# Two steps of VectorE trade places in the expert search: low split first, transpose second

## The chip, the cores and the metric

The kernel runs on one core of one Trainium2 chip. The metric is the device time of one execution in microseconds (us); the number compared is the median over several executions. The profile is of one further execution.

## The reference, cut to what matters

One inference step of a hybrid encoder: 512 prompt frames and 32 sample frames of width 1024 go through attention, an mLSTM branch, a merge, and then a product-key retrieval of single-neuron experts (PEER). Only that last part is touched here. Each frame scores 2 x 128 sub-keys for each of 8 heads, takes the best 16 pairs per head, and sums 128 experts out of 16384:

```
s = einsum('nhpd,hpkd->nhpk', q, sub_keys)          # then top 16 of each side, top 16 of the sums
u = expert_u[eidx]                                   # 128 rows of 1024 per frame
vv = expert_v[eidx]
act = gelu(einsum('nhkd,nd->nhk', u, xb), approximate=False)
out = einsum('nhk,nhkd->nd', g * act, vv)
```

## The kernel before, in words

For most frames the kernel does not gather expert rows. It multiplies the whole table `peer_u` with 416 frames (function `search`), stores the gelu of the product, and later multiplies with the whole table `peer_v` (function `experts`), weighted by a dense routing matrix that is built during the search. The other 128 (frame, head group) slots gather their rows by indirect DMA.

The search has 129 steps, written out by hand in the same order on every engine (function `steps`), with semaphores between engines and one in-order queue on each. Tile n is 128 experts by 1024. For a tile, this happens:

- SyncE loads it (`hidden.load`, L1436) into one of three slots of `u_nat`. For tiles 0 to 29 it comes already turned; from tile 30 on it is raw, in four DMAs (L1251). Step n issues the load of tile n + 3, which waits until tile n has been transposed (raw tiles), and then the store of the gelu of tile n - 1, which waits for that gelu.
- VectorE transposes raw tiles (`hidden.transpose`, L1454) into one of two slots of `u_turned`: in step n it turns tile n + 2, waiting for its DMA and for the low split of tile n.
- ScalarE makes the high part (`hidden.split_high`, L1464): in step n for tile n + 1, waiting for the transpose and for the product of tile n - 1, whose buffer it takes.
- VectorE (for tiles 2 to 29 GpSimd, L1485) makes the low part, u minus its high part (`hidden.split_low`, L1480): in step n for tile n + 1, waiting for the high part of that tile.
- TensorE multiplies (`hidden.product`, L1493, 24 matmuls of 128x128 by 416 columns), waiting for the low part; ScalarE takes the gelu (L1501).

Beside this chain, the same steps hold the rest of the work. VectorE, after its two operations on tiles, runs pieces of the top-16 sorts (L1910 to L1996), in some steps a batch of routing rows (L1684), and one or two dot products of gathered rows (`gathered.dot`, L1377), which wait for the indirect DMA of their row. GpSimd in each step issues the indirect DMAs (`gathered.fetch`, L1362), each of which waits for the dot product that frees one of three row buffers, and then writes four routing rows (`first_rows`, L1684) in about half of the steps. ScalarE writes the other factor of the routing batch, and in some steps all of it (L1831, L1837, L1864, L1875), and copies the routed result out (L1871). TensorE, after the product of step n, multiplies the routing batches of step n - 1 (`route`, L1802, four small matmuls a batch) and waits there for GpSimd's rows. The class `Plan` sets by fixed costs in which step each piece stands; it does not depend on the order inside a VectorE step.

Of the kernel before, what the change touches and what calls it, by code (L numbers as in the profile page):

```python
# [14 lines left out]
P = 128  # L15
# [1626 lines left out]
def search(nc, k, hold, hidden, gathered, peer_v):  # L1642
# [35 lines left out]
    def first_rows(eng, b, ready):  # L1678

        eng.wait_ge(pick_out, turns(plan.turned_for(b)))  # L1680
        after(eng, routed, b - AREAS + 1)
        for f in range(FEW):
            c = plan.column(b) + f
            ins = eng.tensor_scalar(first[:, b % AREAS, f, :], iota[:, :], chosen[:, 0, c:c + 1], chosen[:, 2, c:c + 1], ALU.is_equal, ALU.mult)  # L1684
        ins.then_inc(ready, 1)
# [21 lines left out]
    with nc.Block() as block:  # L1707
# [189 lines left out]
        def _(dve):  # L1897
# [109 lines left out]
            pieces = sorts()  # L2007

            def step(n):
                if n + 2 < P:  # L2010
                    hidden.transpose(dve, n + 2)
                if n + 1 < P and not hidden.on_pool(n + 1):
                    hidden.split_low(dve, n + 1)
                for _ in range(plan.sort.get(n, 0)):
                    next(pieces)
                for b in plan.routing.get(n, []):
                    if b in plan.on_vector:
                        first_rows(dve, b, vector_first_ready)
                for m in plan.dots.get(n, []):
                    gathered.dot(dve, m)  # L2020
            steps(dve, step)
            assert next(pieces, 0) == 0
            gathered.weigh(dve)
# [214 lines left out]
```

## Time and profile before

| | |
|---|---|
| runs | 1967.46, 1969.74, 1973.33 us; median 1969.74 us |
| profiled execution | 1967.85 us |
| span of its instructions | 1966.0 us |
| PE (matmul) busy | 1889.6 us, 96% |
| DVE (VectorE) busy | 1372.4 us, 70% |
| ACT (ScalarE) busy | 873.9 us, 44% |
| POOL (GpSimd) busy | 855.0 us, 43% |

The span runs from the first to the last instruction; the profiled execution's own time is 1.85 us more. PE is the matmul side of TensorE, PEld its weight loads, which overlap matmuls. The search is the stretch from 643 to 1367 us: the products of line 1493 start at 642.9 and the last one starts at 1367.0. The share of busy time is a mean over stages with different limits, so it has to be read by stage.

### The profile page before, as it was taken

The page shows a single profiled execution, that of the slowest core. Times are in us where ns is not written, and L with a number is a line of the kernel's source. Part 1 is how long each engine was busy: PE and PEld are TensorE (multiplying, and loading weights), DVE is VectorE, ACT ScalarE, POOL GpSimd, SP SyncE. Part 2 cuts the span into 40 slices and gives each one's busy share as a digit, 9 for nine tenths or more (in the row PEclk, how much of TensorE's full clock was granted, in tenths as well). Part 3 has the DMA queues.
Part 4 walks back from the last instruction along what each step waited for, and adds up shares of the span by engine and source line. Part 5 has one row for each costly group of instructions (what it writes and reads, how often), then busy time and mean ns, then how long its engine had stood idle before and what let it go on. Part 6 is the DMA issues. An engine that isn't in the chain of part 4 may idle for free. (4 is left out here: it accounts for less than half of the span.)

```text
span 1966.0 us, 32250 instructions
## 1 busy us (share of the span) xinstructions
PE 1889.6 (96%) x11529; PEld 1799.4 (92%) x11529; DVE 1372.4 (70%) x2645; ACT 873.9 (44%) x1839; POOL 855.0 (43%) x670
## 2 busy tenths in 40 slices
PE   7999999998989999998999999999999999999998
PEld 6988878887979998998998999999999999999997
DVE  3125746666541898899999877776677777777775
ACT  4021122234131437688888778763333333333333
POOL 4425323331114359699798875751122222222210
PEclk8999999999989999999999999999999999999999
DMA  7632189887711445999999999999799999999982
GB/s 174 117 98 77 53 211 282 270 259 255 179 54 23 137 149 173 278 285 282 289 294 279 283 303 315 320 294 327 257 339 337 352 330 341 350 333 344 351 298 93
DMA packets 325954, 481.08 MB, mean 245 GB/s; under 512 B 37628, under 2 KB 250108, under 8 KB 322468
## 3 DMA queue, kind: packets, MB, share of 16 engines
q1 hardware_dynamic: 287724, 341.63, 56.7%
q0 software_dynamic: 36864, 134.23, 21.2%
q10 hardware_dynamic: 1208, 3.16, 0.4%
q8 instruction: 92, 1.51, 0.3%
q14 instruction: 66, 0.54, 0.1%
HBM read 393.81 MB, written 83.97 MB: 243 GB/s over the span
## 5 line engine op out<-in xcount | busy, mean ns | idle before, releaser
L1493 PE MATMUL ps<-x_high,split_high 128*128 128x416 f32 x1024 | 371.5, 363 | 7.7 <-DVE split_low L1480 5.1
L1493 PE MATMUL ps<-x_high,split_low 128*128 128x416 f32 x1024 | 362.3, 354 | 0.0
L1493 PE MATMUL ps<-x_low,split_high 128*128 128x416 f32 x1024 | 360.5, 352 | 0.0
L2140 PE MATMUL ps<-hid_high,split_high 128*128 128x416 f32 x1024 | 358.9, 350 | 1.5 <-PEq L1707 1.5
L2140 PE MATMUL ps<-hid_low,split_high 128*128 128x416 f32 x1024 | 358.8, 350 | 0.0
L2140 PE MATMUL ps<-hid_high,split_low 128*128 128x416 f32 x1024 | 358.7, 350 | 0.0
L1362 POOL DMA_INDIRECT gathered_rows<-in_peer_v_dram,gathered_index x128 | 135.6, 1059 | 416.9 <-DVE gathered_acc L1399 342.4
L2083 ACT CAST split_high<-area 128x1024 fp32r<-128x1024 f32 x127 | 133.3, 1049 | 383.5 <-PE ps L2140 382.7
L1684 POOL TENSOR_SCALAR area<-iota_row,chosen 128x128 f32<-128x128 f32 x240 | 291.4, 1220 | 2.2
L2111 DVE TENSOR_TENSOR split_low<-area,split_high 128x1024 fp32r<-128x1024 f32 x127 | 155.6, 1225 | 134.4 <-ACT split_high L2083 134.4
L1362 POOL DMA_INDIRECT gathered_rows<-in_peer_u_dram,gathered_index x128 | 152.5, 1192 | 137.7 <-DVE gathered_rows L1377 102.1
L1493 PEld LDWEIGHTS ps<-x_high,split_high 128*128 128x128 f32 x1024 | 193.9, 189 | 14.2 <-DVE split_low L1480 7.4
L1493 PEld LDWEIGHTS ps<-x_low,split_high 128*128 128x128 f32 x1024 | 194.3, 190 | 2.5
L2140 PEld LDWEIGHTS ps<-hid_high,split_high 128*128 128x128 f32 x1024 | 192.2, 188 | 3.4 <-issue 1.8
L1493 PEld LDWEIGHTS ps<-x_high,split_low 128*128 128x128 f32 x1024 | 193.2, 189 | 2.2
L2140 PEld LDWEIGHTS ps<-hid_high,split_low 128*128 128x128 f32 x1024 | 192.2, 188 | 1.7
L2140 PEld LDWEIGHTS ps<-hid_low,split_high 128*128 128x128 f32 x1024 | 192.3, 188 | 1.5
L1377 DVE SCALAR_TENSOR_TENSOR gathered_rows<-gathered_rows,gathered_x 128x1024 f32<-128x1024 f32 x128 | 161.9, 1277 | 42.6 <-DMA gathered_rows<-in_peer_u_dram,gathered_index 41.3
L393 PE MATMUL ps<-xnT_high,w_high 128*128 128x272 f32 x576 | 173.4, 301 | 1.0 <-ACT mk_nat L592 1.0
L393 PE MATMUL ps<-xnT_high,w_low 128*128 128x272 f32 x576 | 167.0, 290 | 0.0
L393 PE MATMUL ps<-xnT_low,w_high 128*128 128x272 f32 x576 | 166.6, 289 | 0.0
L1399 DVE SCALAR_TENSOR_TENSOR gathered_acc<-gathered_rows,gathered_weight,gathered_acc 128x1024 f32<-128x1024 f32 x125 | 160.0, 1280 | 2.0
(293 smaller groups left out, 3789.2 us busy)
## 6 DMA issues: line engine op xcount, KB each, us to landing
area<-in_peer_v_dram SPq DMA_DIRECT2D x128, 512.0 KB, 5.6
u_nat<-in_peer_u_dram SPq DMA_DIRECT2D x392, 128.0 KB
routing<-dense SPq DMA_DIRECT2D x26, 1024.0 KB, 6.7
area<-hidden SPq DMA_DIRECT2D x128, 208.0 KB, 7.4
hidden<-gelu_out SPq DMA_DIRECT2D x124, 208.0 KB, 4.6
w_raw<-in_w_in_dram SPq DMA_DIRECT2D x44, 512.0 KB, 6.0
mv_nat<-in_peer_u_dram SPq DMA_DIRECT2D x120, 128.0 KB, 3.6
u_nat<-turned_u SPq DMA_DIRECT2D x30, 512.0 KB
```

The source lines that it names most:

```text
L393: ins = nc.tensor.matmul(pe_out, a(kk), b(kk), start=(kk == 0 and p == 0), stop=(kk == KD - 1 and p == 2))
L1362: self.nc.gpsimd.indirect_dma_start(self.rows[:, m % RING, :], None, table[0], bass.IndirectOffsetOnAxis(ap=self.index[:, m % ALL:m % ALL ...
L1377: self.nc.vector.scalar_tensor_tensor(out=row, in0=row, scalar=1.0, in1=self.x[:, self.part(m), :], op0=ALU.mult, op1=ALU.mult, accum_out= ...
L1399: ins = self.nc.vector.scalar_tensor_tensor(out=acc, in0=row, scalar=w, in1=acc, op0=ALU.mult, op1=ALU.add)
L1493: ins = self.nc.tensor.matmul(self.k.ps[:, b, 0:N], w[:, b, kk, :], x[:, kk, 0:N], start=(kk == 0 and p == 0), stop=(kk == KD - 1 and p == 2))
L1684: ins = eng.tensor_scalar(first[:, b % AREAS, f, :], iota[:, :], chosen[:, 0, c:c + 1], chosen[:, 2, c:c + 1], ALU.is_equal, ALU.mult)
L2083: nc.scalar.copy(v_high[:, n % 2, :], v_nat[:, n % V, :]).then_inc(v_high_done, 1)
L2111: nc.vector.tensor_tensor(v_low[:, n % 2, :], v_nat[:, n % V, :], v_high[:, n % 2, :], ALU.subtract).then_inc(v_low_done, 1)
L2140: ins = nc.tensor.matmul(ps[:, kk, 0:N], v[:, b, kk * P:(kk + 1) * P], h[:, b, :], start=(n == 0 and p == 0), stop=(n == P - 1 and p == 2))
```

## The change

In a step of the search, VectorE's two operations on tiles trade places. Before, step n transposed tile n + 2 and then made the low part of tile n + 1; now it makes the low part of tile n + 1 first and transposes tile n + 2 second. Everything behind the two stays in its order, on VectorE and on the other engines. Steps 0 to 28 hold at most one of the two and stay as they are: the first transpose inside the search is in step 28, and VectorE makes the low parts of tile 1 (step 0) and of tiles 30 to 127 (steps 29 to 126).

```diff
             def step(n):
+                if n + 1 < P and not hidden.on_pool(n + 1):
+                    hidden.split_low(dve, n + 1)
                 if n + 2 < P:
                     hidden.transpose(dve, n + 2)
-                if n + 1 < P and not hidden.on_pool(n + 1):
-                    hidden.split_low(dve, n + 1)
                 for _ in range(plan.sort.get(n, 0)):
                     next(pieces)
```

## Rows read from the trace of the kernel before

**Rows 1.** One window: length, busy us (count) of each engine, PEclk, DMA share, GB/s.

```profile
794.00:1078.00 284.00, 272.80 (x1596) 265.11 (x1595) 266.44 (x631) 230.91 (x550) 235.09 (x193) 0.99 0.97 289
```

**Rows 2.** Waits inside the search: who waited for whom, us in total, times, longest.

```profile
POOL gathered_rows L1362 <- DVE gathered_rows L1377: 107.0, 41, 7.8
...
DVE split_low L1480 <- ACT split_high L1464: 40.7, 32, 3.7
PEld ps L1802 <- POOL area L1684: 19.8, 12, 4.1
...
DVE u_turned L1454 <- DMA u_nat<-in_peer_u_dram: 17.2, 13, 3.6
...
PEld ps L1493 <- DVE split_low L1480: 7.4, 9, 1.8
```

**Rows 3.** Groups by line, VectorE: busy, mean ns, then idle before and releaser.

```profile
L1454 DVE STREAM_TRANSPOSE u_turned<-u_nat 128x1024 uint32<-128x1024 uint32 x98 | 121.5, 1239 | 17.3 <-DMA u_nat<-in_peer_u_dram 17.2
```

**Rows 4.** Timeline of TensorE weight loads: start, length, then [idle before <- releaser].

```profile
1191.65 1.05 PEld L1802 LDWEIGHTS ps<-area 128*128 128x128 f32 x8
...
1197.09 1.05 PEld L1802 LDWEIGHTS ps<-area 128*128 128x128 f32 x8
```

**Rows 5.** Timelines of DVE, POOL and PEld around a stall of TensorE at 929.

```profile
907.65 1.24 DVE L1454 STREAM_TRANSPOSE u_turned<-u_nat 128x1024 uint32<-128x1024 uint32 x1
...
911.99 1.27 DVE L1480 TENSOR_TENSOR split_low<-u_turned,split_high 128x1024 fp32r<-128x1024 f32 x1 [3.10 <-ACT split_high L1464]
...
916.75 1.32 DVE L1377 SCALAR_TENSOR_TENSOR gathered_rows<-gathered_rows,gathered_x 128x1024 f32<-128x1024 f32 x1
...
918.87 1.24 POOL L1362 DMA_INDIRECT gathered_rows<-in_peer_u_dram,gathered_index  x1 [1.54 <-DVE gathered_rows L1377]
...
929.12 1.78 PEld L1802 LDWEIGHTS ps<-area 128*128 128x128 f32 x8 [2.95 <-POOL area L1684]
```

**Rows 6.** PEld timelines at three more such stalls.

```profile
1021.33 0.97 PEld L1802 LDWEIGHTS ps<-area 128*128 128x128 f32 x8 [1.27 <-POOL area L1684]
...
1083.52 1.78 PEld L1802 LDWEIGHTS ps<-area 128*128 128x128 f32 x8 [4.12 <-POOL area L1684]
...
1294.54 3.23 PEld L1802 LDWEIGHTS ps<-area 128*128 128x128 f32 x16 [2.83 <-POOL area L1684]
```

**Rows 7.** DVE and PEld, a late stretch that begins at a wait for ScalarE.

```profile
1059.57 1.23 DVE L1480 TENSOR_TENSOR split_low<-u_turned,split_high 128x1024 fp32r<-128x1024 f32 x1 [1.93 <-ACT split_high L1464]
...
1073.71 1.18 DVE L1480 TENSOR_TENSOR split_low<-u_turned,split_high 128x1024 fp32r<-128x1024 f32 x1
...
1074.94 0.19 PEld L1493 LDWEIGHTS ps<-x_high,split_high 128*128 128x128 f32 x1 [0.75 <-DVE split_low L1480]
```

**Rows 8.** DVE and PEld, a late stretch that begins at a gathered row.

```profile
799.11 1.23 DVE L1377 SCALAR_TENSOR_TENSOR gathered_rows<-gathered_rows,gathered_x 128x1024 f32<-128x1024 f32 x1 [2.01 <-DMA gathered_rows<-in_peer_u_dram,gathered_index]
...
813.28 1.18 DVE L1480 TENSOR_TENSOR split_low<-u_turned,split_high 128x1024 fp32r<-128x1024 f32 x1
...
814.51 0.19 PEld L1493 LDWEIGHTS ps<-x_high,split_high 128*128 128x128 f32 x1 [1.77 <-DVE split_low L1480]
```

**Rows 9.** Timelines of DVE and PEld where a transpose waits for its tile.

```profile
1279.25 1.25 DVE L1454 STREAM_TRANSPOSE u_turned<-u_nat 128x1024 uint32<-128x1024 uint32 x1 [1.62 <-DMA u_nat<-in_peer_u_dram]
...
1341.76 1.25 DVE L1454 STREAM_TRANSPOSE u_turned<-u_nat 128x1024 uint32<-128x1024 uint32 x1 [3.59 <-DMA u_nat<-in_peer_u_dram]
...
1342.93 1.18 DVE L1480 TENSOR_TENSOR split_low<-u_turned,split_high 128x1024 fp32r<-128x1024 f32 x1
...
1344.16 0.19 PEld L1493 LDWEIGHTS ps<-x_high,split_high 128*128 128x128 f32 x1 [1.17 <-DVE split_low L1480]
...
1348.96 0.19 PEld L1493 LDWEIGHTS ps<-x_high,split_high 128*128 128x128 f32 x1 [0.31 <-DVE split_low L1480]
```

**Rows 10.** Line 1684 on POOL: ns min/median/max.

```profile
L1684 POOL TENSOR_SCALAR area<-iota_row,chosen x240: 783/797/3824, 742.0 to 1309.5; 128x128 f32<-128x128 f32 x120
```

**Rows 11.** Groups by line, the same line on POOL: busy, mean ns, idle before.

```profile
L1684 POOL TENSOR_SCALAR area<-iota_row,chosen 128x128 f32<-128x128 f32 x240 | 291.4, 1220 | 2.2
```

## The prediction, made before the changed kernel ran

> **What bounds the kernel now.** I read the busy shares by stage, then the waits, then timelines around the places where TensorE stands still. In the stage where the change acts, from tile 30 on, TensorE's matmuls are busy 272.8 of 284 us while VectorE is busy 266.4, ScalarE 230.9 and GpSimd 235.1 [rows 1]. The reader is to see four engines almost full at once: TensorE sets the pace, and VectorE is hardly behind. In a quiet step the routing loads of TensorE come at 1191.65 and 1197.09, so a step with one routing batch takes 5.44 us [rows 4], and it cannot be shorter whatever VectorE does. Gain or loss can only sit where TensorE leaves this pace.
>
> The waits inside the search say where that is [rows 2]. TensorE's weight loads wait 19.8 us for GpSimd's routing rows, in 12 places, and 7.4 us for VectorE's low part, in 9 places. VectorE itself waits 40.7 us for ScalarE's high part in 32 places and 17.2 us for the tile's DMA in 13. GpSimd waits 107.0 us for VectorE's dot products, which free its row buffers. So VectorE reaches TensorE by two roads: the low part, directly, and the dot products, by way of GpSimd's queue. The change moves the two roads in opposite senses.
>
> **The change, part by part.** Nothing is added or removed: each step from 29 on holds one transpose and one low split as before, and the same semaphores. The quantity that moves is the start-to-start time of a transpose and the operation behind it, 1.17 us (1341.76 to 1342.93 in [rows 9]; the length itself is 1239 ns in the mean [rows 3], and operations overlap a little). Call it T. What T is worth depends on what VectorE last waited for. I call that the head of a stretch, because behind it VectorE runs without a gap until its next wait.
>
> Head is the wait for ScalarE's high part. Before, the transpose ran inside that wait: it starts at 907.65, VectorE then idles 3.10 us, and the low split starts at 911.99 [rows 5]. After, VectorE waits the same time for the high part with nothing done, makes the low part at the same moment, and only then turns the next tile. Low parts don't move: from one to the next there is still a transpose, a low split and the other work. But sorts, routing rows and dot products of that step come T later, and stay T later until the next head of another kind. A late stretch with such a head begins at 1059.57 and ends in the wait of 0.75 us for the low part at 1074.94 [rows 7]; this wait is not cured.
>
> Head is a gathered row, inside the dot product. The dot at 799.11 waited 2.01 us for its row [rows 8]. Behind it stood transpose, then low split; now it is the low split first. All low parts of the stretch come T earlier and the dot products stay where they are. Here the wait of 1.77 us before 814.51 goes down by T, to 0.6.
>
> Head is the tile's DMA, inside the transpose. At 1341.76 the transpose had waited 3.59 us, with the low split of a tile that was long ready queued behind it, and TensorE lost 1.17 us and then 0.31 us [rows 9]. Now the low split goes ahead of the wait, and both losses vanish: 1.48 us. What is late next is nothing of VectorE's: the product starts when the one before it is through. The work behind the transpose comes T earlier too, because the low split was done inside the wait. That holds at 1279.25, where 1.62 us were waited [rows 9].
>
> Now the sum. A gain of TensorE is swallowed at its next wait for GpSimd, if GpSimd's own head hasn't moved; a loss there stays. So I follow the waits for GpSimd.
>
> At 929.12 TensorE waits 2.95 us for rows that GpSimd wrote behind the fetch at 918.87, which waited 1.54 us for the dot at 916.75, whose head is the wait for ScalarE at 911.99 [rows 5]. All of it comes T later: +1.17. At 1021.33 (1.27 us) GpSimd had run without waiting from a fetch whose dot product again stood behind a wait for ScalarE: +1.17. At 1083.52 (4.12 us) the head is the one at 1059.57 [rows 6, 7]: +1.17. At 1294.54 (2.83 us) [rows 6] the head is the DMA wait of 1279.25: -1.17. What TensorE gains at 808 to 832 and at 1231 lies ahead of such waits and is swallowed: 0. The end of the search gives -1.48, and nothing stands behind it to swallow it, since the first product of the next stage waits for the last one of the search. Sum: 3 x 1.17 - 1.17 - 1.48 = +0.86 us.
>
> Two costs are taken at nothing. First, SyncE and ScalarE. SyncE's next load of a raw tile waits for a transpose, and this comes up to 2 T = 2.3 us later; but its queue also waits in each step for the gelu of the product two tiles behind, which comes later than the transpose in a quiet step. If that cover is gone, tile DMAs land up to 2.3 us later; VectorE's transposes then wait, with the low part already made, and TensorE feels it only one step on, with 5.44 us to spare. ScalarE's high split waits for the transpose and for a product; where VectorE is late, the transpose becomes the later one. I treat this as a rival.
>
> Second, GpSimd's own speed. Its routing row takes 797 ns at the median and up to 3824 [rows 10], and 1220 in the mean [rows 11]: VectorE's operations slow it, and the order of these changes. Both signs are possible. Bound: the excess of 0.42 us per row (1220 less 797), one row of each step moved from a slow to a quiet neighbour or back, over some 12 steps in which GpSimd runs without a wait ahead of such a place: 5 us either way. I take 0, because per step the same VectorE operations run, and keep both ends.
>
> The Trainium skill, SBUF — State Buffer, section Who interferes with whom, says that a VectorE instruction with two SBUF inputs contends with a GpSimd instruction that reads SBUF, and one with a single input outside the 2-port modes does not. The low split is of the first kind and the transpose of the second. Before, GpSimd's fetch ran beside the transpose and its rows beside the low split; now it is the fetch beside the low split and the first row beside the transpose. By that rule alone the rows would come sooner, and the sum would be negative; the spread from 783 to 3824 ns agrees that neighbours matter but not that this pair does. It is in the second rival.
>
> The profiled execution took 1967.85 us (1966.0 of span and 1.85 around it). With +0.86 it is 1968.7; the median of the runs is 1.89 us above that execution, so I forecast 1970.6.
>
> **The rivals.** Forecast, T cancels: 1970.6, own range 1967 to 1975.
>
> Slower, by dot products and GpSimd. All heads that matter are waits for ScalarE, so each of the 12 places where TensorE waits for GpSimd [rows 2] grows by T, also those that now end just in time. For: 32 waits for ScalarE against 13 for DMA [rows 2], and the delay adds up, since a later TensorE makes later high parts. Against: the places that I followed don't all have that head. Twelve times 1.17 is +14.0; I price it at eight places, +9.4, so 1979.1. It decides from six places on (5.9 us, 0.3%).
>
> Faster, by low parts and GpSimd's rows. All 7.4 us of waits for the low part go [rows 2], and GpSimd, with its rows beside transposes, gives back what would swallow them. For: the losses at 1344 and 1349 surely go [rows 9]. Against: of the 7.4 us, 1.48 go for sure, and the 0.75 of [rows 7] stays. Price: 1969.7 - 7.4 = 1962.3.
>
> Slower, because ScalarE is held. In a late stretch the transpose ends up to 2.3 us later than now, and ScalarE's queue (gelu, routing factors) stands behind the high split that waits for it. It has 284 - 230.9 = 53.1 us free over about 50 steps, 1.1 a step [rows 1]; if ten late steps each run over by that, +11, 1981. For: ScalarE is 81% busy. Against: TensorE needs these results only a step later.
>
> **How the numbers follow.** The forecast 0.57, slower by GpSimd 0.18, faster 0.20, slower by ScalarE 0.05. A measurement of this kernel can tell about 0.3%, 5.9 us, from no change. The forecast lies wholly within that, so same is 0.57, faster 0.20, slower 0.23. The range must reach into both sides: from near the faster case, 1963, to the eight-place case, 1979.
>
> **What would show it.** Idle time of VectorE before the low split should grow, from 40.7 us to about 70 (32 waits, T less than fully each), and its wait for the tile's DMA should fall from 17.2 us to under 5. TensorE's wait for the low part should fall from 7.4 us to about 2, without a wait near 1344. Its wait for GpSimd should grow by 3 to 6 us. The transposes should show starts right behind low splits. I am wrong if TensorE's wait for GpSimd moves by more than 8 us either way, or if ScalarE shows waits for the transpose that delay the gelu.

## The result, and the profile after

The changed kernel takes 1977.01 us (median of 20 runs, 1971.06 to 1983.06) against 1970.70 us of the kernel before (20 runs, 1960.96 to 1977.63). The ratio is 1.0041, with a 95% interval of 1.0031 to 1.0050: slower by 0.41%, 6.3 us, where +0.86 us was forecast. It is inside the stated range of 1963 to 1979, but the likeliest case, no difference beyond 0.3%, did not come; the first rival did, slower by way of GpSimd, priced at 1979.1. Its working was not right in all points either: the experiments show a second cause that it does not name, slower rows on GpSimd.

The profiled execution took 1976.86 us, with a span of 1975.0 us, 9.0 more than before; the medians are 6.3 us apart, so some of the 9.0 is the difference of two single executions. Where do the 9.0 us arise? The first view is line 1493 by source: its weight loads, with minimum, median and maximum in ns and the first and last start in us, first of the kernel before, then of the changed one.

```profile
L1493 PEld LDWEIGHTS ps<-x_high,split_high x1024: 186/188/333, 642.9 to 1366.5; 128*128 128x128 f32 x171
```

```profile
L1493 PEld LDWEIGHTS ps<-x_high,split_high x1024: 186/188/333, 643.7 to 1374.3; 128*128 128x128 f32 x171
```

The products start 0.8 us later, which no change of the search can cause, and end 7.8 us later: 7.0 us arise inside the search. By the product of 814.51 the changed kernel has made up the 0.8 us (see below), and it loses everything after that. The length of a load is the same, 188 ns at the median. So TensorE isn't slower, it waits more. The waits inside the search of the changed kernel, with the same columns as [rows 2]:

```profile
POOL gathered_rows L1362 <- DVE gathered_rows L1377: 124.9, 45, 6.0
...
DVE split_low L1480 <- ACT split_high L1464: 53.1, 44, 5.1
...
PEld ps L1802 <- POOL area L1684: 30.9, 20, 3.9
...
ACT split_high L1464 <- DVE u_turned L1454: 11.5, 12, 2.5
...
DVE u_turned L1454 <- DMA u_nat<-in_peer_u_dram: 4.3, 5, 1.9
...
PEld ps L1493 <- DVE split_low L1480: 3.4, 4, 1.8
```

Against [rows 2] the reader is to see three things. The two waits that the change could cure did shrink: for the low part from 7.4 to 3.4 us, for the tile's DMA from 17.2 to 4.3. VectorE's idle time before the low split grew from 40.7 to 53.1 us, since the transpose no longer fills it. And TensorE's wait for GpSimd's routing rows grew from 19.8 us in 12 places to 30.9 in 20. The sum of the two waits of TensorE, 27.2 us before and 34.3 after, moved by 7.1 us, which is the 7.0 us of the search. ScalarE, which waited 0.3 us for transposes before, now waits 11.5 us.

How much of this would another execution show? The kernel swap_from119 (below) has the old order in every step up to 118, and its profile is in effect a second one of the old order:

```profile
DVE split_low L1480 <- ACT split_high L1464: 21.6, 21, 3.2
PEld ps L1802 <- POOL area L1684: 20.9, 17, 3.1
```

The total wait for GpSimd repeats (19.8 and 20.9 us), and so does its growth: a kernel with the new order up to step 78 (swap_to78) shows 29.0 us. The number of places does not repeat (12 and 17), nor does VectorE's idle time before the low split (40.7 and 21.6). That this idle time grows with the new order is seen in the pairs of kernels below too (32.9 to 60.1 us and 16.8 to 38.4); by how much here can't be read from one profile.

At the place of [rows 5] the dot product comes later as forecast. These are timelines of DVE, POOL and PEld of the changed kernel:

```profile
917.95 1.32 DVE L1480 TENSOR_TENSOR split_low<-u_turned,split_high 128x1024 fp32r<-128x1024 f32 x1 [5.06 <-ACT split_high L1464]
919.20 1.23 DVE L1454 STREAM_TRANSPOSE u_turned<-u_nat 128x1024 uint32<-128x1024 uint32 x1
...
923.89 1.22 DVE L1377 SCALAR_TENSOR_TENSOR gathered_rows<-gathered_rows,gathered_x 128x1024 f32<-128x1024 f32 x1
...
925.93 1.24 POOL L1362 DMA_INDIRECT gathered_rows<-in_peer_u_dram,gathered_index  x1 [3.73 <-DVE gathered_rows L1377]
...
936.27 1.78 PEld L1802 LDWEIGHTS ps<-area 128*128 128x128 f32 x8 [3.85 <-POOL area L1684]
```

From the low split to the dot product it was 4.76 us in [rows 5] (911.99 to 916.75) and is 5.94 now (917.95 to 923.89), 1.18 more, since the transpose stands between them. TensorE's wait for the rows grew from 2.95 to 3.85 us, 0.90 where 1.17 was forecast.

### The profile page after: what moved, and what is told of

The parts are those of the page before. It is cut to its first block and busy times, and to the rows that moved or that the text cites. A ratio compares the mean times of both kernels' runs of the same rounds, so it can differ in the third digit from the quotient of the medians.

```text
span 1975.0 us, 32250 instructions
## 1 busy us (share of the span) xinstructions
PE 1890.6 (96%) x11529; PEld 1798.9 (91%) x11529; DVE 1375.7 (70%) x2645; ACT 875.4 (44%) x1839; POOL 854.5 (43%) x670
## 3 DMA queue, kind: packets, MB, share of 16 engines
q0 software_dynamic: 36864, 134.23, 20.9%
## 5 line engine op out<-in xcount | busy, mean ns | idle before, releaser
L1377 DVE SCALAR_TENSOR_TENSOR gathered_rows<-gathered_rows,gathered_x 128x1024 f32<-128x1024 f32 x128 | 164.2, 1294 | 46.3 <-DMA gathered_rows<-in_peer_u_dram,gathered_index 44.9
```

What stands on the lines that cost most here:

```text
L1377: self.nc.vector.scalar_tensor_tensor(out=row, in0=row, scalar=1.0, in1=self.x[:, self.part(m), :], op0=ALU.mult, op1=ALU.mult, accum_out= ...
```

## The experiments

Eleven kernels ran. Each has runs of the kernel before on the same chip beside it, and ratios are to those; kernels that ran together share them.

**GpSimd relieved, old and new order.** In both kernels GpSimd writes one of its four routing rows per batch and leaves out the other three, so the routed result lacks them:

```diff
-        for f in range(FEW):
+        for f in range(FEW if ready is not first_ready else 1):
```

> The kernel before, with GpSimd writing only one of the four routing rows of each of its batches; the other three rows hold old values, so the routed result is wrong by that and GpSimd has about 60 x 3 rows less to write. Theory (the swap's loss goes through GpSimd's rows): TensorE's 19.8 us of waits for those rows go, so 1948 to 1955 us; this is the base for the next run. The rival (a later transpose holds ScalarE or the tile loads) says the same of this kernel.

> The changed kernel with the same three of four GpSimd rows left out. Theory: with GpSimd never late there is nothing that turns later dot products into a wait of TensorE, and only the earlier low parts are left, so 2 to 7 us below light_before. Rival (a later transpose holds ScalarE's queue or the tile loads): 4 to 8 us above light_before, as the change was in full.

Measured: 1956.07 us in the old order (ratio 0.9930, 0.9910 to 0.9950) and 1950.64 in the new one (0.9905, 0.9886 to 0.9925). The first is just above its range of 1948 to 1955, the second inside its range. With GpSimd never late (neither kernel shows a wait of TensorE for it), the swap gains 5.4 us instead of losing 6.3. The two intervals just overlap, but of the 36 pairs of one run of each kernel the new order is the faster in 35. The first waits are of light_before, the second of light_after:

```profile
PEld ps L1493 <- DVE split_low L1480: 17.7, 15, 3.3
```

```profile
PEld ps L1493 <- DVE split_low L1480: 9.1, 11, 2.0
...
DVE u_turned L1454 <- DMA u_nat<-in_peer_u_dram: 6.2, 5, 3.0
```

The gain is in the wait for the low part, 17.7 to 9.1 us. In light_after ScalarE waits more for the transpose (16.0 us, against 1.9 in light_before) than in the changed kernel (11.5 us), and yet the swap gains. So a later transpose of this size does not explain the loss, and the loss goes through GpSimd.

**The swap in a part of the steps.** The order was made to depend on the step, `if n < 79:`, `if n >= 79:`, `if n >= 119:` and `if 29 <= n < 37:` (shown here for the first, against the kernel before; the comment is not in the kernels)

```diff
-                if n + 2 < P:
-                    hidden.transpose(dve, n + 2)
-                if n + 1 < P and not hidden.on_pool(n + 1):
-                    hidden.split_low(dve, n + 1)
+                if n < 79:                              # or one of the other conditions
+                    if n + 1 < P and not hidden.on_pool(n + 1):
+                        hidden.split_low(dve, n + 1)
+                if n + 2 < P:
+                    hidden.transpose(dve, n + 2)
+                if not (n < 79):
+                    if n + 1 < P and not hidden.on_pool(n + 1):
+                        hidden.split_low(dve, n + 1)
```

> The two operations swapped in steps 0 to 78 alone, the old order from step 79. Theory: the loss sits where VectorE runs its sorts and GpSimd's rows end TensorE's waits, so TensorE enters step 79 some 9 us late, as in the changed kernel, and nothing is won back: 1977 to 1981 us, at or above the changed kernel's 1977.0. Rival (the loss comes from tile loads and the late steps): within 3 us of 1970.7.

> Old order up to step 78, swapped from step 79 on, where every step of VectorE has idle time. Theory: only gains of low parts behind late tile loads, some of them swallowed by GpSimd: 1967 to 1971 us. Rival (loss spread over all steps): 1973 to 1976.

> Swapped only from step 119 on, where no routing batch is left to swallow a gain. Theory: the 1.48 us of waits for the low part of tiles 123 and 124 go, so 1.5 us below the kernel before, about 1969.2, unless the next stage begins with another wait. Rival: no difference, because the start of the next stage waits for the routing data and not for the last product.

> Swapped only in steps 29 to 36, a stretch whose head is a gathered row, so that the dot products are not later. In the prediction this was worth 0 at the end. In the changed kernel TensorE waited 1.37 and 2.12 us for GpSimd there, while GpSimd's rows took longer beside the low split. If slower rows are the cause, both waits show here too and TensorE leaves step 36 some 2 to 3 us late, 1971 to 1974 us; if they came from the changed kernel's other differences, they are absent and the time is within 1.5 us of the kernel before.

Measured against 1970.51 us of the kernel before: 1980.15 with the swap up to step 78 (ratio 1.0048, 1.0030 to 1.0066), 1968.57 from step 79 (0.9986, 0.9970 to 1.0002), 1970.56 from step 119 (0.9999, 0.9984 to 1.0014), and 1972.69 in steps 29 to 36 alone (1.0017, 1.0001 to 1.0034). The two halves, +9.6 and -1.9 us, add up to +7.7, which agrees with the +6.3 of the whole, since each half is known to some 3 us either way. The loss sits where VectorE has its sorts; where it has idle time in every step there is a small gain, whose interval just holds zero.

The last of the four hits a step of the prediction. In steps 29 to 36 the head is a gathered row, dot products are not later, and I had counted nothing. TensorE's loads of routing batches there, in that kernel:

```profile
827.62 0.97 PEld L1802 LDWEIGHTS ps<-area 128*128 128x128 f32 x8 [1.38 <-POOL area L1684]
...
835.11 1.50 PEld L1802 LDWEIGHTS ps<-area 128*128 128x128 f32 x8 [2.12 <-POOL area L1684]
```

The changed kernel waits 1.37 and 2.12 us at the same two batches; the kernel before waited only at the second, 0.43 us. The cause is on GpSimd. Its timeline in the kernel before, then in swap_29_36 (the changed kernel has the same lengths, 4.98 and 6.25):

```profile
818.60 0.94 POOL L1362 DMA_INDIRECT gathered_rows<-in_peer_u_dram,gathered_index  x1 [3.32 <-DVE gathered_rows L1377]
819.59 4.16 POOL L1684 TENSOR_SCALAR area<-iota_row,chosen 128x128 f32<-128x128 f32 x4
823.91 1.03 POOL L1362 DMA_INDIRECT gathered_rows<-in_peer_u_dram,gathered_index  x1 [0.16 <-issue]
824.98 5.46 POOL L1684 TENSOR_SCALAR area<-iota_row,chosen 128x128 f32<-128x128 f32 x4
```

```profile
821.37 1.17 POOL L1362 DMA_INDIRECT gathered_rows<-in_peer_u_dram,gathered_index  x1 [4.36 <-DVE gathered_rows L1377]
822.58 5.00 POOL L1684 TENSOR_SCALAR area<-iota_row,chosen 128x128 f32<-128x128 f32 x4
827.74 1.03 POOL L1362 DMA_INDIRECT gathered_rows<-in_peer_u_dram,gathered_index  x1 [0.17 <-issue]
828.81 6.25 POOL L1684 TENSOR_SCALAR area<-iota_row,chosen 128x128 f32<-128x128 f32 x4
```

From the fetch to the end of the second batch it is 11.84 us before (818.60 to 830.44) and 13.69 now (821.37 to 835.06): the same instructions take 1.85 us more. VectorE beside them, first in the kernel before, then in swap_29_36:

```profile
821.69 1.39 DVE L1377 SCALAR_TENSOR_TENSOR gathered_rows<-gathered_rows,gathered_x 128x1024 f32<-128x1024 f32 x1
...
823.01 1.23 DVE L1454 STREAM_TRANSPOSE u_turned<-u_nat 128x1024 uint32<-128x1024 uint32 x1
...
829.78 1.24 DVE L1454 STREAM_TRANSPOSE u_turned<-u_nat 128x1024 uint32<-128x1024 uint32 x1
```

```profile
824.45 1.40 DVE L1377 SCALAR_TENSOR_TENSOR gathered_rows<-gathered_rows,gathered_x 128x1024 f32<-128x1024 f32 x1
...
825.78 1.22 DVE L1480 TENSOR_TENSOR split_low<-u_turned,split_high 128x1024 fp32r<-128x1024 f32 x1
...
832.56 1.22 DVE L1480 TENSOR_TENSOR split_low<-u_turned,split_high 128x1024 fp32r<-128x1024 f32 x1
```

Each batch of rows lasts until past the next dot product. Before, what followed that dot product was a transpose, and the batches ended beside it, at 823.75 and 830.44. Now the low split follows it and falls into the batch: 5.00 us for 4.16, and 6.25 for 5.46. The fetch, which starts just behind a dot product, took 1.17 us for 0.94.

**GpSimd's rows beside VectorE's operations.** Appended to the kernel before, 24 rows beside 40 VectorE operations of each pattern (T transpose, L low split, D dot product, S eight maxima of a sort). Cut to the loop over the patterns:

```diff
+    for pattern in ("", "T", "L", "D", "DL", "TLSD", "LTSD", "S"):
+        with nc.Block() as block:
+            @block.vector
+            def _(dve, first=steps):
+                ...
+                    ops[pattern[i % len(pattern)]](i // len(pattern) % 2).then_inc(step_done, 1)
+            @block.gpsimd
+            def _(pool, first=rows):
+                ...
+                    nc.gpsimd.tensor_scalar(row_out[:, i, :], row_in[:, :], row_at[:, 0:1], row_at[:, 1:2], ALU.is_equal, ALU.mult)
```

> The kernel before with eight patterns appended at its end, each 24 of GpSimd's routing rows beside 40 VectorE operations: none, transposes, low splits, dot products, dot and low split in turn, the old step order with a piece of sort, the new one, sorts alone. The time is that of the kernel before plus some 400 us and says nothing; the rows' mean length is read. Expected: 0.80 us alone and beside transposes and sorts; longer beside low splits and dots. If a dot followed at once by a low split is worse than either alone, over 1.3 us a row; the two step orders, run in a ring, within 10% of each other, which would put the effect on where GpSimd's rows begin and not on the order itself.

The busy time of those rows by stretch, one line per pattern in the order of the list: window, its length, busy us of POOL (rows), granted clock of TensorE, DMA share and rate.

```profile
1974.80:1993.40 18.60, 18.59 (x24) 0.50 0.00 0
1994.10:2012.70 18.60, 18.57 (x24) 0.50 0.00 0
2039.60:2094.60 55.00, 54.97 (x24) 0.50 0.00 0
2095.10:2150.40 55.30, 55.28 (x24) 0.50 0.00 0
2150.80:2206.00 55.20, 55.16 (x24) 0.50 0.00 0
2206.40:2234.90 28.50, 28.49 (x24) 0.50 0.00 0
2256.30:2285.10 28.80, 28.77 (x24) 0.50 0.00 0
2306.30:2324.90 18.60, 18.56 (x24) 0.50 0.00 0
```

A row takes 0.77 us alone, beside transposes and beside sorts. Beside low splits, dot products or the two in turn the 24 rows take 55 us, but VectorE's 40 operations end after 46.7 us, and the last rows run alone. So the length of a row beside them has to be read while they run (minimum, median and maximum in ns, of the rows beside low splits):

```profile
L2260 POOL TENSOR_SCALAR row_out<-row_in,row_at x14: 1404/3511/3919, 2039.6 to 2085.5; 128x128 f32<-128x128 f32 x14
```

It is 3.5 us, four and a half times as long as alone, or three VectorE operations to one row; beside dot products it is 3.53 and beside the two in turn 3.52 us. The Trainium skill, SBUF — State Buffer, section Who interferes with whom, gives the rule, that two SBUF inputs on VectorE contend with a GpSimd instruction that reads SBUF and that one input, outside the 2-port modes, does not; here the measurement agrees with both halves of it. A dot followed at once by a low split is no worse than either alone, so that part of my guess falls. And the two step orders, run in a ring, take 28.5 and 28.8 us, 1% apart. In the mean the order costs GpSimd's rows nothing. What is left is where in VectorE's step GpSimd's work stands, and in the kernel that is not free: a fetch waits for a dot product, the rows queue behind the fetch, and the batch ends behind the next dot product, where a transpose used to be and the low split is now. The timeline shows this at two batches; that it is so at the others is not shown.

**Rows ahead of fetches on GpSimd, old and new order.** If rows that stand behind a fetch are the cause, by coming late or by being slow, it helps to free them from the fetch:

```diff
-                for m in plan.fetch.get(n, []):
-                    gathered.fetch(pool, m)
                 for b in plan.routing.get(n, []):
                     if b not in plan.on_vector and b not in plan.on_scalar:
                         first_rows(pool, b, first_ready)
+                for m in plan.fetch.get(n, []):
+                    gathered.fetch(pool, m)
```

> The kernel before, with GpSimd writing the routing rows of a step ahead of that step's fetches, so that a row no longer queues behind a fetch that waits for a dot product of the same step. Theory: part of TensorE's 19.8 us of waits for rows goes, but fetches and gathered rows come 4 to 8 us later in the saturated steps and VectorE waits for them: 1962 to 1975 us. It is the base for the next run.

> The changed kernel with the same order on GpSimd. If the loss of the change comes from rows queued behind fetches that wait for later dot products, most of the 6.3 us goes: within 2.5 us of rows_first_before. If it comes from GpSimd's rows being slower beside the new order of VectorE, it stays: 5 to 7 us above rows_first_before.

Measured against 1969.59 us: 1968.35 in the old order (ratio 0.9992, 0.9978 to 1.0006), and 1966.59 in the new one (0.9975, 0.9963 to 0.9986). The loss of 6.3 us is gone, and the new order is 1.8 us ahead (the two intervals overlap, so that much alone isn't shown). Waits of rows_first_after inside the search:

```profile
PEld ps L1493 <- DVE split_low L1480: 18.4, 17, 2.1
...
PEld ps L1802 <- POOL area L1684: 3.9, 3, 2.3
...
PEld ps L2140 <- DVE split_low L2028: 3.3, 1, 3.3
```

TensorE's wait for GpSimd's rows is down from 30.9 to 3.9 us; part of it comes back as a wait for the low part (18.4 us instead of 3.4). The reason is probably that fetches are later now and VectorE's dot products wait longer for gathered rows (50.2 us against 44.9). In the base, rows_first_before, the same two waits are 2.4 and 21.1 us: the swap now adds 1.5 us to the first and takes 2.7 from the second. ScalarE waits 36.0 us for transposes in rows_first_after and 3.8 in the base, and again the swap loses nothing by it. What is left is 0.25% below the kernel before, the only kernel with all its rows that is faster than it beyond the interval.

**Dot products ahead of the sorts, old and new order.** The dots were moved behind the low split:

```diff
-                for m in plan.dots.get(n, []):        # at the end of the step
-                    gathered.dot(dve, m)
...
+                for m in plan.dots.get(n, []):        # right behind hidden.split_low(dve, n + 1)
+                    gathered.dot(dve, m)
```

> The kernel before (transpose, low split), with the dot products moved ahead of sorts and routing rows inside a VectorE step. Theory: dot products come up to 2.3 us earlier in the steps with sorts, GpSimd's fetches with them, and TensorE's waits for GpSimd shrink: 1962 to 1970 us, unless the gathered rows are not there yet and the dot product then blocks the sorts. Rival (dot times don't matter): 1970.7 within 3 us.

> Low split, dot products, transpose, then sorts and routing rows: the swap of the change, but without making the dot products later. Theory: the loss of the change was the lateness of the dot products, so this is no slower than dots_before_sorts, 0 to 5 us below it. Rival (the later transpose itself costs): 4 us or more above dots_before_sorts, since the transpose is even later here.

Measured against 1969.92 us: 1984.57 with transpose, low split, dots (ratio 1.0080, 1.0057 to 1.0104) and 1983.27 with low split, dots, transpose (1.0073, 1.0053 to 1.0093). The first expectation was a miss: I had expected a gain and it lost 14.7 us. The waits of dots_before_sorts:

```profile
DVE gathered_rows L1377 <- DMA gathered_rows<-in_peer_u_dram,gathered_index: 59.5, 24, 19.9
...
PEld ps L1493 <- DVE split_low L1480: 19.0, 17, 2.6
PEld ps L1802 <- POOL area L1684: 15.8, 9, 4.8
```

The wait for GpSimd did shrink, 19.8 to 15.8 us, as the theory has it, but the wait for the low part went from 7.4 to 19.0: a dot product ahead of the sorts meets a row that hasn't landed and blocks them and all behind. The second expectation held: with the dots not behind the transpose, the new order is no slower than the old one. But the waits of dots_first are others:

```profile
ACT split_high L1464 <- DVE u_turned L1454: 116.2, 68, 4.1
...
PEld ps L1493 <- DVE split_low L1480: 25.3, 24, 3.4
...
PE ps L1802 <- ACT dense L1871: 7.9, 5, 3.4
PEld ps L1802 <- POOL area L1684: 7.6, 5, 3.4
```

Here the transpose, behind the dots, is so late that ScalarE waits for it in 68 places, and TensorE waits 7.9 us for ScalarE. A later transpose is thus not free at any size: it reaches TensorE here, and in light_after, with 16.0 us of ScalarE's waits, it cost less than the swap gained. The two kernels come out near each other with different waits, so this pair supports the theory weakly.

## Why the prediction was right and wrong

**Right.** That TensorE's pace stays and only its waits move; that the low part comes earlier behind the heads that are a gathered row or a tile's DMA, and not behind the wait for ScalarE; that the dots come 1.17 us later in the last case (1.18 measured); that a later transpose is covered on ScalarE and SyncE at this size. ScalarE does wait for transposes, 11.5 us instead of 0.3, but light_after shows a gain with 16.0 us of it, so the rival in which ScalarE is held falls. The totals of the waits moved in the directions forecast, and that for the tile's DMA by the amount (under 5 us forecast, 4.3 measured).

**Wrong, by its own sign.** The wait for GpSimd was to grow by 3 to 6 us, and more than 8 was to mean "I am wrong". It grew by 11.1. VectorE's idle time before the low split was forecast at 70 us and is 53.1. That the time lies inside the stated range says little for the working: the forecast was 0.86 us of change, and 6.3 came.

**Wrong, the sum.** The step that failed is "I follow the waits for GpSimd". I followed four of the twelve waits that the old trace showed and shifted each by 1.17 us; the wait of 2.30 us before 903.33 was not among them. By tile, eight of the twelve places are among the twenty of the changed kernel, four are gone, and twelve are new. Some of that is one execution against another, since two profiles of the old order differ in such places too. But the new waits behind the products of tiles 33, 45, 57, 58 and 64 stand in both profiles that have the new order there and in none of the three that keep the old order up to step 78: batches that used to arrive in time. The rows of waits name only those that are late; the slack of the others was in the timeline and I didn't read it. The first rival named these, "those that now end just in time", and I gave it 0.18. Nor did the followed places move by 1.17 each: 929.12 grew by 0.90, and that of 4.12 us before 1083.52 is 3.06 in the changed kernel, with 1.54 us at the tile after it.

**Wrong, what T gives in a stretch.** The wait of 1.77 us before 814.51 was to go down to 0.6. It is 1.80, and the product starts at 814.51 in both kernels. From the gathered row's dot to the low split it is 1.15 us now (800.24 to 801.39) where it was 2.32 (799.11 to 801.43), so the low part did come T earlier behind its head. But a wait is counted from the product before, and that comes earlier too: a stretch gives T once, at its first waits (0.16 and 1.16 us before, 0.32 now), and not again at 814.51. The head itself is where it was, 156.5 us behind the first product of the search against 156.2.

**Wrong, the cost taken at nothing.** For GpSimd's own speed I took 0 "because per step the same VectorE operations run". The mean is indeed the same, 28.5 against 28.8 us for 24 rows. But GpSimd's work is tied to the dot products, and behind a dot product the change put a two-input operation where a one-input one had been. I had looked at the first row of a batch, which gains a quiet neighbour; the end of the batch gained a loud one. In steps 29 to 36, where I counted 0, this costs 1.85 us over two batches in the trace and 2.2 us in the median, with an interval that just leaves out zero.

**Wrong, the end.** The gain of 1.48 us at the end was to be safe, "nothing stands behind it to swallow it". The low parts do come earlier, but the first product of the next stage needs the routing data from memory. In the changed kernel:

```profile
1375.31 0.59 DVE L2026 TENSOR_TENSOR area<-area,area 128x416 f32<-128x416 f32 x1 [2.92 <-DMA area<-routing]
...
1377.98 0.19 PEld L2140 LDWEIGHTS ps<-hid_high,split_high 128*128 128x128 f32 x1 [3.14 <-DVE split_low L2028]
```

VectorE waits 2.92 us for that DMA, TensorE 3.14 us for VectorE; in the kernel before VectorE waited 0.8 us there and TensorE started at 1368.89. So of the 9.0 us, 1.3 arise here (7.8 late at the last product, 9.1 late here). In swap_from119, too, VectorE waits 3.0 us for that DMA, and the next stage starts 3.8 us behind the last product (1366.3 to 1370.13) where it was 2.4 before (1366.5 to 1368.89): what the last products gain is given back there. Its median, 1970.56 against 1970.51, agrees, but an interval of 3 us to either side can't tell 1.48 us from nothing.

**Open.** The wait of 2.83 us before 1294.54 [rows 6] did not shrink by 1.17 us but went altogether, though a fetch ahead of it starts 3.5 us behind its dot product in both kernels, where others need 0.8. Two profiles with the old order there disagree as well: swap_from119 shows 1.73 us at that tile, swap_29_36 none, so one execution doesn't settle it. And nothing separates, step by step, how much of the loss before step 79 is the later dots and how much the slower rows; both end when the rows no longer queue behind the fetch.

## What to carry to other kernels

When two operations on one engine trade places, list every other engine's queue that starts behind each of them, and what it will now run beside, to its end and not only at its start. For a loss through a queue, the waits that a trace shows are only the late ones: look up the slack of the rest too, since a shift of T can turn every slack below T into a wait. Take a second profile of the same order before counting places: here the total held and the places did not. And work that others wait for should not queue behind an instruction that waits for something else: freeing GpSimd's rows from its fetches turned a change that cost 6.3 us into one that, with it, is 3.0 us below the kernel before in the medians (1966.59 against 1969.59). The freed rows alone, in the old order, are at 1968.35, not told from it.

## What the runs showed of the hardware

A 128x128 tensor_scalar on GpSimd takes 0.77 us beside VectorE's transposes or maxima and 3.5 us beside an unbroken run of its 128x1024 operations with two SBUF inputs; mixed with them in a step it is 1.2 us, whatever the order (28.5 and 28.8 us for 24). That such operations, one after another without a gap, still let one of GpSimd's rows through for every three of them (40 in 46.7 us, a row in 3.5), and that two different ones in turn are no worse than one kind, I had not expected.
